# A conformer-like encoder layer on eight cores: transposes of activations moved from TensorE to DMAs issued by SyncE

### Which function is being tuned?

```python
def sandwich(x, y_fn, g_pre, g_post, shift, scale, gate, weight):
    h = rms_norm(x, g_pre) * (1.0 + scale[:, None, :]) + shift[:, None, :]
    y = rms_norm(y_fn(h), g_post)
    return x + weight * gate[:, None, :] * y

def hybrid_mixer(...):
    proj = h @ w_in + b_in                      # 1024 -> 2304
    # oa: 8 heads, window of own chunk (64) and 2 back, ALiBi, sinks
    # ob: 8 heads, own chunk and 8 back, learned relative bias
    y = concat([rms_norm(oa, g_grp_a), rms_norm(ob, g_grp_b)])
    return y @ w_out + b_out

mod = (silu(c) @ w_ada + b_ada).reshape(bsz, 9, 1024)
x = sandwich(x, swiglu_1, ..., mod[:, 0:3], 0.5)     # 1024 -> 2816 -> 1024
x = sandwich(x, hybrid_mixer, ..., mod[:, 3:6], 1.0)
x = sandwich(x, swiglu_2, ..., mod[:, 6:9], 0.5)
```

### What was edited?

All transposes except those of the first half's first norm are issued by SyncE as transposing DMAs, from the scaled bf16 buffer straight into `HT`. Modulation then runs in place on `HT` in SBUF. The group weight, which was applied when the turned attention output was copied out of PSUM, is a row `GROW` that VectorE multiplies in when it scales; the copy `oht` is gone. The masked half of the farthest key block (ko = -4) is no longer cleared by GpSimd after the exponential: that block has a buffer of its own, zeroed once per half, and the exponential writes only the visible part in two instructions. The scheduler gets a queue for SyncE with 3.0 us for a transpose, and while the scores of the first four tiles run it lets only the first eight `fills` go, spread over them. One load of down weights moves.

```diff
-        def turn(hf, m, bank):
-            w.wait_ge(*at("oscaled", hf, m))
-            claim(bank)
-            for k in range(8):
-                ins = e.transpose(out=PSB[:, bank, k * 128:(k + 1) * 128], in_=YB[:, k * 128:(k + 1) * 128], identity=IDENTB[:])
-            ins.then_inc(*done("oturned", hf, m))
...
         def out_proj(hf, m, hh, bank):
-            w.wait_ge(*at("oht", hf, m))
+            w.wait_ge(*at("oflip", hf, m))
...
-            def after(t):
-                if t >= 1:
-                    back(hf, 1, t - 1, (t - 1) % 2, 4, 5)
-            down(hf, 0, before, after)
+            down(hf, 0, before)
...
+        def mod(hf, s, t):                       # VectorE; ScalarE does k = 4..7
+            mod_ready(s)
+            w.wait_ge(*at(*flipped(hf, s, t)))
+            for k in range(4):
+                tile = HT[:, k, t * 128:(t + 1) * 128]
+                ins = e.tensor_scalar(out=tile, in0=tile, scalar1=GMOD[:, s, k:k + 1],
+                                      scalar2=MODT[:, 3 * s * 8 + k:3 * s * 8 + k + 1], op0=ALU.mult, op1=ALU.add)
+            ins.then_inc(*done("mod_d", hf, s, t))
...
-                        ins = e.tensor_scalar(out=YB[:, cs], in0=XH[:, m % 2, cs],
-                                              scalar1=ST[:, C_OR + 2 * m + grp:C_OR + 2 * m + grp + 1], scalar2=None, op0=ALU.mult)
+                        ins = e.scalar_tensor_tensor(out=YB[:, cs], in0=XH[:, m % 2, cs],
+                                                     scalar=ST[:, C_OR + 2 * m + grp:C_OR + 2 * m + grp + 1], in1=GROW[:, cs],
+                                                     op0=ALU.mult, op1=ALU.mult)
...
-                elif kind == "oht":
...
-                elif kind == "clear":
...
+            if PLAN[hf].pairs[s][2] == -4:
+                e.activation(out=dst[:, :, :, 0:64], in_=src[:, :, :, 0:64], func=AF.Exp, scale=0.125)
+                e.activation(out=dst[64:128, :, :, 64:128], in_=src[64:128, :, :, 64:128], func=AF.Exp,
+                             scale=0.125).then_inc(*done("exp", hf, s))
...
+        def flip(hf, s, t):                      # SyncE
+            w.wait_ge(*at("scaled", hf, s, t))
+            if s == 2:
+                w.wait_ge(*at("oproj", hf, t, 1))
+            else:
+                f = 0 if s else 1
+                w.wait_ge(*at("up", hf if s else 0, f, len(ORDER[0][f]) - 1 if s == 0 else len(ORDER[hf][0]) - 1))
+            e.dma_start_transpose(out=HT[:, :, t * 128:(t + 1) * 128],
+                                  in_=XBUF[xbuf_of(hf, s, t)]).then_inc(*landed(*flipped(hf, s, t)))
...
+            for name in PLAN[hf].order["sp"]:
+                kind, m = name
+                if kind == "oflip":
+                    w.wait_ge(*at("oscaled", hf, m))
+                    e.dma_start_transpose(out=HT[:, :, m * 128:(m + 1) * 128], in_=YB[:]).then_inc(*landed("oflip", hf, m))
+                elif kind == "flip":
+                    flip(hf, 2, m)
+                else:
+                    save(m)
...
                 if name in self.fills:
                     k = self.fills.index(name)
-                    behind = k < 13 and k + 1 < 14.0 * (s + 1) / self.first[4]
-                    return (1.5 if behind else 3, t)
+                    if s < self.first[4]:
+                        return (1.5, t) if k < 8.0 * (s + 1) / self.first[4] else None
+                    return (1.5 if k < 13 else 2.5, t)
...
-                step("dve", ("scale", m), 1.05, [("onroot", m), ("turn", m - 1) if m else None], 0)
-                step("pe", ("turn", m), 0.46, [("scale", m)], 0, 1)
-                step("dve", ("oht", m), 1.25, [("turn", m)], 0, 0, ("turn", m))
+                step("dve", ("scale", m), 1.45, [("onroot", m), ("oflip", m - 1) if m else None], 0)
+                step("sp", ("oflip", m), 3.0, [("scale", m)], 0)
...
-                step("pe", ("back", m), 0.46, [("pre", m)], 0, 2)
-                step("act", ("mod_a", m), 1.85, [("back", m)], 0, 0, ("back", m, "a"))
-                step("dve", ("mod_d", m), 1.38, [("back", m)], 0, 0, ("back", m, "d"))
+                step("sp", ("flip", m), 3.0, [("pre", m)], 0)
+                step("act", ("mod_a", m), 1.2, [("flip", m)], 0)
+                step("dve", ("mod_d", m), 0.8, [("flip", m)], 0)
```

More of the change, by code:

```diff
@@ L40, in emit @@
         return self
-    matmul = transpose = activation = copy = memset = dma_start = emit
+    matmul = transpose = activation = copy = memset = dma_start = dma_start_transpose = emit
     tensor_copy = tensor_tensor = tensor_scalar = scalar_tensor_tensor = reciprocal = tensor_tensor_reduce = emit
@@ L188, in build_nc @@
     PT = [R1b[:, 11264 + i * 1024:12288 + i * 1024] for i in range(3)]
-    PT += [R2b[:, 18512 + i * 1024:19536 + i * 1024] for i in range(2)]
+    PT += [R2b[:, 18512 + i * 1024:19536 + i * 1024] for i in range(3)]
     NPT = 5
@@ L298, in __init__ @@
             self.first.append(self.n)
-            self.todo = {e: [] for e in ("pe", "act", "dve", "pool", "dma")}
+            self.place, self.tenant, turn, holder = [], [], 0, {}
+            for s, (m, kind, ko) in enumerate(self.pairs):
+                i = NPT if ko == -4 else turn % NPT
+                turn += ko != -4
+                self.place.append(i)
+                self.tenant.append(holder.get(i))
+                holder[i] = s
+            self.todo = {e: [] for e in ("pe", "act", "dve", "pool", "sp", "dma")}
             self.info = {}
@@ L330, in describe @@
                     step("dma", ("landed", item), 5.5, [("load", item)])
-            for q in range(6):
+            for q in range(7):
                 step("pool", ("wd", q), 0.7, [("pv", n - 1)], 4)
@@ L459, in run @@
                         kind = "fill" if name in self.fills else name[0]
-                        if engine in ("pe", "pool", "dma") and kind in seen and kind in ("score", "pv", "fill", "part", "load", "wd", "landed", "turn", "out", "back"):
+                        if engine in ("pe", "pool", "dma") and kind in seen and kind in ("score", "pv", "fill", "part", "load", "wd", "landed", "out"):
                             continue
@@ L486, in run @@
                     if frees is not None:
[L487 to L491, removed]
+                        for b in self.bank[frees]:
                             pool[b] = end[name] + 0.12
@@ L541, in ht_wait, with back @@
                 w.wait_ge(*at("mod_d", hf, s, t))
-        def back(hf, s, t, xb, b0, b1):
-            w.wait_ge(*at("scaled", hf, s, t))
+        def back(t, xb, b0, b1):
+            w.wait_ge(*at("scaled", 0, 0, t))
             claim(b0)
@@ L550, in back @@
                 ins = e.transpose(out=PSB[:, bk, c0:c0 + 128], in_=XBUF[xb][:, k * 128:(k + 1) * 128], identity=IDENTB[:])
-            ins.then_inc(*done("turned", hf, s, t))
-            drained[b0] = [("mod_d", hf, s, t)]
-            drained[b1] = [("mod_a", hf, s, t)]
+            ins.then_inc(*done("turned", 0, 0, t))
+            drained[b0] = [("mod_d", 0, 0, t)]
+            drained[b1] = [("mod_a", 0, 0, t)]
         def gg_row(s, bank):
@@ L583, in gu, with down @@
                 spent[item] = ("up", hf, f, i)
-        def down(hf, f, before, after):
+        def down(hf, f, before):
             for t in range(TPH):
@@ L646, in first_hooks @@
             if i == 11:
-                back(0, 0, 4, 0, 6, 7)
+                back(4, 0, 6, 7)
             if i == 12:
-                back(0, 0, 5, 1, 6, 7)
-                back(0, 0, 6, 2, 6, 7)
+                back(5, 1, 6, 7)
+                back(6, 2, 6, 7)
             if i == 13:
-                back(0, 0, 7, 0, 6, 7)
+                back(7, 0, 6, 7)
             if i == 21:
                 gg_row(0, 7)
-        def second_hooks(i):
-            if i == 3:
-                back(1, 0, 7, 0, 6, 7)
         def proj(hf, i, g, tb, bank):
@@ L831, in mixer @@
                     part(hf, name[1], name[2], name[3], banks[0])
-                elif kind == "turn":
-                    turn(hf, name[1], banks[0])
                 elif kind == "out":
                     out_proj(hf, name[1], name[2], banks[0])
-                elif kind == "back":
-                    back(hf, 2, name[1], name[1] % 2, banks[0], banks[1])
         for hf in range(2):
-            gu(hf, 0, first_hooks if hf == 0 else second_hooks)
+            gu(hf, 0, first_hooks if hf == 0 else lambda i: None)
             def before(t):
@@ L844, in before @@
                     gg_row(1, 7)
-            def after(t):
-                if t >= 1:
-                    back(hf, 1, t - 1, (t - 1) % 2, 4, 5)
-            down(hf, 0, before, after)
+            down(hf, 0, before)
             mixer(hf)
             gu(hf, 1, lambda i: None)
[L853 to L856, removed]
+            down(hf, 1, lambda t: None)
     def act_program(e, w):
@@ L875, in mod_ready, with first_mod @@
             w.wait_ge(*at("modt", 3 * s, 1))
-        def mod(hf, s, t, b1):
```

(55 more changed lines are left out.)

127 lines of the change are left out of this document (61 added, 66 removed).

### What does the profiler show before the change?

The page is one execution under the profiler, slowest core; times in us unless marked ns, Lnnn a source line. Parts: engine busy times, 40 slices in busy tenths (PEclk is TensorE's granted clock), DMA queues, the critical chain, the costliest instruction groups (busy, mean ns, idle before and its releaser), DMA issues.

```text
span 1322.2 us, 20118 instructions; the slowest of 8 cores (1305.2 to 1322.2 us)
## 1 busy us (share of the span) xinstructions
PE 1229.3 (93%) x7299; PEld 589.9 (45%) x7299; DVE 571.3 (43%) x1042; ACT 422.4 (32%) x755; POOL 222.6 (17%) x405
## 2 busy tenths in 40 slices
PE   2689999999998999989999999999999799999997
PEld 2344344454554444434444444444455444443443
DVE  3136614882778653211442212144268675521122
ACT  3242113342566532111332111134366554211111
POOL 3010101331122220011320001012023212101000
PEclk9799899999998999999999999999999899999999
DMA  9996997758342557694558564400733155769311
GB/s 179 171 203 102 166 189 124 134 98 152 50 96 61 109 102 136 116 167 150 163 144 170 111 130 80 80 1 17 127 48 66 34 96 99 142 108 167 76 48 64
DMA packets 32089, 148.03 MB, mean 112 GB/s; under 512 B 3402, under 2 KB 8567, under 8 KB 20344
## 3 DMA queue, kind: packets, MB, share of 16 engines
q0 software_dynamic: 25984, 129.51, 55.0%
q1 hardware_dynamic: 6008, 17.22, 3.7%
HBM read 257.06 MB, written 8.40 MB: 201 GB/s over the span
## 4 chain that ended last, share of the span: by engine, by line
PE 82%; DMA 8%; ACT 3%; issue 2%; DVE 2%; POOL 2%; ACTq 0%; another core or an unknown queue 0%; DVEq 0%; POOLq 0%
PE psall L597 21%; PE psall L573 16%; PE psall L578 16%; PE psall L708 10%; PE psall L666 6%; DMA RING<-w_gu 6%; PE psall L727 4%; PE psall L680 2%; PE psall L791 2%; ACT R L971 2%; PE psall L550 1%; DMA R<-w_adat 1%; PE psall L762 1%; DMA RING<-w_adat 1%; POOL R L1504 1%
## 5 line engine op out<-in xcount | busy, mean ns | idle before, releaser
L597 PE MATMUL psall<-R 128*128 128x512 bf16 x1408 | 307.5, 379 | 0.0
L1116 DVE TENSOR_TENSOR R<-SG,psall 128x512 bf16<-128x512 f32 x136 | 93.4, 687 | 353.8 <-PE psall L578 347.5
L573 PE MATMUL psall<-HT,RING 128*128 128x512 bf16 x928 | 225.2, 386 | 19.4 <-DMA RING<-w_gu 15.4
L578 PE MATMUL psall<-HT,RING 128*128 128x512 bf16 x928 | 222.5, 383 | 0.0
L597 PEld LDWEIGHTS psall<-R 128*128 128x128 bf16 x1408 | 137.1, 98 | 161.9
L896 ACT ACTIVATE SG<-psall 128x512 f32<-128x512 f32 x136 | 81.2, 597 | 381.1 <-PE psall L573 363.3
L573 PEld LDWEIGHTS psall<-HT,RING 128*128 128x128 bf16 x928 | 91.1, 99 | 132.4 <-issue 27.9
L708 PE MATMUL psall<-HT,RING 128*128 128x512 bf16 x640 | 145.8, 379 | 0.0
L578 PEld LDWEIGHTS psall<-HT,RING 128*128 128x128 bf16 x928 | 91.9, 99 | 113.5 <-issue 7.1
L971 ACT ACTIVATE R<-psall 128x1024 bf16<-128x1024 f32 x101 | 100.6, 1022 | 37.2 <-PE psall L762 23.9
L1436 POOL TENSOR_SCALAR ST<-ST 128x1 f32<-128x1 f32 (+1 forms) x108 | 31.7, 294 | 401.1 <-ACT SG L907 211.1
(11 more groups left out here) (144 smaller groups left out, 1072.1 us busy)
## 6 DMA issues: line engine op xcount, KB each, us to landing
RING<-w_gu POOLq DMA_DIRECT2D x53, 1024.0 KB, 9.0
R<-w_down POOLq DMA_DIRECT2D x44, 512.0 KB, 15.6
RING<-w_in POOLq DMA_DIRECT2D x10, 1024.0 KB, 9.3
RING<-w_adat POOLq DMA_DIRECT2D x8, 1024.0 KB, 10.1
out<-X SPq DMA_DIRECT2D x16, 512.0 KB, 2.6
R<-w_adat POOLq DMA_DIRECT2D x6, 1024.0 KB, 16.5
R<-w_gu POOLq DMA_DIRECT2D x5, 1024.0 KB, 71.9
X<-x POOLq DMA_DIRECT2D x8, 512.0 KB, 35.7
```

The source lines that it names most:

```text
L573: ins = e.matmul(PS[bG][:], lhsT=rb[:, k, jj * 128:(jj + 1) * 128], rhs=HT[:, k, tb * 512:(tb + 1) * 512], start=(k == 0), stop=(k == 7))
L578: ins = e.matmul(PS[bU][:], lhsT=rb[:, k, 256 + jj * 128:256 + (jj + 1) * 128], rhs=HT[:, k, tb * 512:(tb + 1) * 512], start=(k == 0), sto ...
L597: ins = e.matmul(PS[b0 + hh][:], lhsT=AT[:, t // 4, j, (t % 4) * 128:(t % 4 + 1) * 128], rhs=WD[:, j, hh * 512:(hh + 1) * 512], start=(j = ...
L1116: e.tensor_tensor(out=AT[:, tb, g % 11 * 2 + jj, :], in0=SG[:, i % 2, :], in1=PS[(i % 3) * 2 + 1][:], op=ALU.mult).then_inc(*done("mul", h ...
```

### How long did it take before?

| what | value |
|---|---|
| time, median of 3 runs | 1322.63 us |
| the profiled execution's own time | 1323.73 us |
| its span, slowest core | 1322.2 us |
| TensorE (PE) busy | 1229.3 us, 93% |
| VectorE (DVE) busy | 571.3 us, 43% |
| ScalarE (ACT) busy | 422.4 us, 32% |
| GpSimd (POOL) busy | 222.6 us, 17% |
| share of TensorE in the chain that ended last | 82% |
| DMA in that chain | 8% |
| TensorE's granted clock, this core | 0.976 |
| packets of GpSimd's software queue / SyncE's hardware queue, share of 16 engines | 55.0% / 3.7% |
| SyncE's 512 KB stores of X, issue to landing, median | 2.6 us |

### Faster or slower?

The kernel now needs 7.8% more time.

The changed kernel takes 1428.9 us (median of 4 runs, 1415.62 to 1449.06) against 1322.06 us for the kernel before in the same comparison: a ratio of 1.078, 95% interval 1.069 to 1.088. It is slower by 106.8 us.

What follows compares the result with a forecast made beforehand. TensorE was taken to bound the kernel at the change, so work removed should come off almost one for one: 1322.6 - 9 - 15 - 4 + 5 = about 1300 us, range 1278 to 1332 with 8 chances in 10.

Steps and rivals of the forecast that it cites:

- a transpose at 3 to 5 us: Latency assumed for each DMA transpose, twice in each mixer tile's chain, in place of a half microsecond on TensorE.
- 5 us in all for the ends of the two mixers: Charge where modulation of the last tiles releases the next gate products: 2 to 3 us a half, 5 us in all.
- the projections did not cover it: Inside the mixer, the held-back projections were said to be able to cover the DMA transposes' latency; nothing charged there.
- 0.44 us a tile, 9 us for 21 tiles in three stages: In the down products, transposes taken off TensorE were to save 0.44 us a tile, 9 us for 21 tiles.
- The wait for GpSimd's clearing: In the mixers' exponential, dropping GpSimd's clearing was to free about 4 us of waits.
- The 35 tiles at or in the mixers: Transposes taken off TensorE for these tiles were to save 0.44 us each, 15 us.
- the 22 us of gain that were forecast: Gain of the whole kernel, from 1322.6 us to about 1300 us.
- The strongest way to a slower time: Small-piece transposes queue behind weight streams, taking 10 us or more: 2 us per mixer tile, 4 us per stage start, near 1345 us.
- The rival that fell: In the mixers, held-back projections thin TensorE's work and lower its clock; undoing this saves 40 us or more; no chance given.

### Why was the prediction wrong?

**The outcome.** About 1300 us was forecast, 1278 to 1332; the change made the kernel 7.8% slower, 1428.9 against 1322.1 us. The main cause is that the transposes share the DMA engines with the weight stream. An undisturbed transpose of 256 KB lands in 2.7 us; beside the stream it took up to 34.7 us. With the gate/up, down and output weights cut to 1 KB per partition from the second feed-forward on (light streams), and nothing else altered, the changed kernel took 1327.9 us: about 100 us less, where the same cut took 13 us off the kernel before.

**The step that failed: "a transpose at 3 to 5 us", and with it 5 us in all for the ends of the two mixers.** At those ends TensorE had nothing left to do but wait for the last transposed tile of the attention output, which landed after 26.5 and 22.9 us; it stood for 21.6 and 18.0 us, 40 us where 5 were charged. A third late pair of transposes, inside the first mixer, cost 33.0 us where nothing was charged. The price was read from SyncE's 512 KB stores, which land in 2.6 us; those are 128 packets of 4 KB. A transpose is 1024 packets of 256 bytes, 64 for each of 16 engines if they are spread evenly. Beside the stream as many transpose packets as weight packets start: 103 to 111 beside 92 to 98 of 4 KB in 2 us, as if each engine served one of either in turn. By that, 64 turns at about 0.32 us for the weight packet and 0.03 us for the transpose's would take 22 us. The packets of the two last transposes moved in 21.6 and 18.3 us, and 4.4 and 4.1 us passed before the first of them, for reasons that no run shows. So the number of packets, times the stream's time for one, sets the wait, and the transpose's own bytes hardly count. When the weights were stored so that they move in 1 KB packets, the same estimate gives 9 us (64 times 0.14), the packets took 8.4 and 8.8 us, the two landings halved to 13.3 and 13.0 us and the kernel took 1387 us.

The Trainium skill's page "DMA: Bandwidth & Descriptors", section "Queues, rings and completion order", states that each DMA engine goes round its queues packet by packet. The counts above agree, at both packet sizes, if a packet record of the trace is such a packet. The Trainium skill's page "Advanced Engine Details and Errata", section "X-Bar Transpose (TRN2)", states that transposing DMAs are as fast as regular ones. Here 256 KB land in 2.7 us at best and SyncE's plain 512 KB stores in a median of 2.6 us, so the traces do not bear it out.

**Why the projections did not cover it.** The prediction held that projections put between would hide the latency inside the mixer. In the first mixer a modulation on ScalarE waited 34.3 us for its transpose, the exponential that ScalarE had next ran only behind it, the scores waited for that, and TensorE stood for 33.0 us in one piece with projections still to do. Three stretches of 35.0, 26.7 and 26.0 us hold 17.7 us of TensorE's work. So in these three places a late transpose cost nearly its whole lateness. The clock adds to it: TensorE was granted 0.97 and 0.98 of its full clock in the mixers before and 0.86 and 0.92 now, 0.63 to 0.72 in the stretches in which it stands. Products of 128x512 in the output projection average 428 ns against 379 before: 52 of the 251, at the lower of the two clock levels, took 617 ns and the others 379, 12 us in all. With the light streams the clock came back to 0.94 and 0.98 in the mixers.

**The price that was right, and the one that was not.** The down products were forecast to gain 0.44 us a tile, 9 us for 21 tiles in three stages. In the two where every transpose landed within 7.3 us the gaps are gone: 79.1 us became 76.0 us, 3 us each. The third, the first in time, took 86.2 us in the changed kernel and up to 95.6 us with the light streams; only when the modulation weights were cut as well did it take 76.1 us, against 81.6 us in the kernel before with light streams. The wait for GpSimd's clearing went as forecast. The 35 tiles at or in the mixers were forecast to gain 15 us. With light streams the second mixer, where the DMA engines' mean share is 0.30, takes 227.8 us where the kernel before takes 230.5 us: a gain of 3 us. TensorE's busy time fell there by 5 us, from 212.6 to 207.8 us, and its idle time rose by 2 us. The first mixer shows no gain in any run (223.9 us at best, with the input weights light, against 219.2 us). So most of that term is not there even beside a light stream: with the modulation weights cut as well, the changed kernel took 1304.6 us, about 4 us less than the kernel before with light streams (1308.3 us, modulation weights in full), and the two intervals overlap. No run shows the 22 us of gain that were forecast.

**The strongest way to a slower time** was named rightly, small pieces that queue behind the weight streams, but priced as 2 us a mixer tile and 4 us a stage, 1345 us. Most transposes are hardly late (median 5.7 us ahead of modulation). Five of the 56 landed after 21.6 to 34.7 us: the first one of the first down products, two in the first mixer beside two weight loads and a copy of keys, and the last one of each mixer beside a burst of weights. Those were not priced.

**The rival that fell.** The change also holds projections back while the first four tiles run. With that rule alone undone the kernel took 1412.9 us, still 6.9% slower than the kernel before, with the clock at 0.84 and 0.90 in the mixers.

**Open.** Between 390 and 425 us two transposes and a copy of keys met two weight loads, and the engines moved only 82 GB/s with packets far longer than usual; alternation alone does not explain that stretch, and it holds 30 of the 70 us that TensorE lost in the three. It vanished with the light streams, but also when the projections were not held back (no wait over 7.4 us there), and then the mixer was as long all the same, 296.1 us, for reasons that no run shows. Whether a mixer would gain with no other DMA traffic at all wasn't tried.

### What carries over to other kernels?

Before an operation goes to the DMA engines, count its packets and look at which loads are in flight when it is issued, not only at the mean share of the engines: that was 0.49 to 0.55 in these mixers before the change, and 0.98 to 1.19 in the stretches where TensorE then stood. Here a chain of work that waited for 64 packets on each engine waited for about as many packets of the weight stream. Time taken from TensorE came back in the changed kernel only where no transpose was late (3 us in each of two stages), because the work queued behind a late one stood with it. If such a transpose must be used beside a stream, two things helped in this kernel: fewer bytes in flight beside it (about 100 us), and smaller packets in the stream (some 40 us, though what small packets cost a kernel without transposes was not measured).

### What was not expected of the hardware?

- One packet for one packet: 264 to 286 transpose packets beside 267 to 269 weight packets of 1 KB in 2 us, 103 to 111 beside 92 to 98 of 4 KB.
- An undisturbed transpose of 128x1024 in bf16 moves its 1024 packets within 1.4 us, from 1.2 to 2.6 us behind its issue; with transposes of both tiles (modulation and attention output) in flight beside 8 KB weight packets and a copy of keys (390 to 425 us) single 256-byte packets took up to 4.7 us and single 8 KB packets up to 12.6 us, against 0.02 and 0.62 us as medians.
- SyncE itself can stand at a transpose: issuing one takes 1.23 us as a median, and 27.7 us once while the transpose ahead of it was still being served (9.1 to 22.1 us at most on the seven other cores).
